# Norm statistics with tokens on partitions, and a spread by products with the identity

## The chip, the cores and the metric

The kernel runs on one core of one Trainium2 chip. The metric is device time in microseconds (us). A core has TensorE (PE, with PEld its weight loads), VectorE (DVE), ScalarE (ACT), GpSimd (POOL) and the queue of transfers on SyncE (SP). An array of SBUF or PSUM has 128 partitions; "128x512" is partitions by elements.

## The reference, cut to what matters

A network of two layers on 512 tokens of 1024 channels. Layer 0 mixes with an SSD (four groups of 512 channels, each normed by itself), layer 1 with an S5; each layer then has a convolved feed-forward part and a per-layer embedding.

```python
def rmsnorm(x, w):
    xf = xf * lax.rsqrt(jnp.mean(xf * xf, axis=-1, keepdims=True) + NORM_EPS)
    return (xf * w.astype(jnp.float32)).astype(x.dtype)

# in ssd_mixer, after the scan and the gate with z:
    yg = y.reshape(bsz, seq, SSD_GROUPS, SSD_D_INNER // SSD_GROUPS)
    yg = yg * lax.rsqrt(jnp.mean(yg * yg, axis=-1, keepdims=True) + NORM_EPS)
    y = yg.reshape(bsz, seq, SSD_D_INNER) * norm_w.astype(jnp.float32)
    return (y @ w_out).astype(u.dtype)

def conv_ffn(u, w_up, conv_w, conv_b, w_down):
    h = dwconv_centred(u @ w_up, conv_w, conv_b)
    return ((jax.nn.silu(h[..., :FFN_HIDDEN]) * h[..., FFN_HIDDEN:]) @ w_down).astype(u.dtype)

def per_layer_embed(h, p_i, norm_w, w_gate, w_proj):
    gate = jax.nn.sigmoid(rmsnorm(h, norm_w) @ w_gate)
    return ((p_i @ w_proj) * gate).astype(h.dtype)

for i in range(DEPTH):                                   # DEPTH = 2
    u = rmsnorm(h, mix_norm_w[i])
    h = h + (ssd_mixer(u, ...) if i == 0 else s5_mixer(u, ...))
    h = h + conv_ffn(rmsnorm(h, ffn_norm_w[i]), ...)
    h = h + per_layer_embed(h, p[i], ple_norm_w[i], ...)
return rmsnorm(h, final_norm_w)
```

## The kernel before, in words

All data lie with channels on partitions and the 512 tokens along the row, so `h` is eight tiles of 128x512. Each engine has a program written out by hand, in its own order; semaphores alone tie the programs together, and nothing is reordered later.

**Products.** A weight is streamed in units of 128x1024. SP loads a unit into `w_raw` (two buffers, free again when the unit before last has been split), ACT copies it rounded into `w_hi` (`hi_to`, L1048), DVE writes the remainder into `w_lo` (`lo_to`, L1496). Moving data are split alike (`uh`, `ul`). `product` on PE (L2127) takes one unit: sixteen products with `w_hi` (L2142 with the high part of the data, L2143 with the low one), then, where a caller hands one in, a function `amid`, then eight products with `w_lo` (L2152). The result gathers in `ring`, banks of PSUM. `hi_to(n)` and `lo_to(n)` stand in the programs of ACT and DVE where the splitting of all units up to n is to be done.

**Norms.** Ten norms need the sum of squares over channels for each token.

- g0 to g3 are those of the SSD groups, four tiles each. ACT squares a tile into one of two buffers `sq`, POOL adds the first three (`add_group_squares`, into `var`), and PE multiplies `var` and the fourth by a matrix of ones (`group_square`, L2230), so that `pe_s`, a bank of PSUM, holds the sum 128 times over, 128x512. DVE scales (L1793, into `var`), ACT takes the root, DVE the reciprocal into `ytmp` (L1798), and DVE multiplies y by the norm's weight and `ytmp` (L1807, into `zs`); ACT and DVE then split the result (`yh_last`, `yl_last` for g3). DVE's program puts the next weight units (`lo_to`) between the reciprocal and the products of y.
- r1 to r6 are those of the model, eight tiles: r1 feeds the feed-forward part of layer 0, r2 the embedding of layer 0, r3 the S5, r4 and r5 the feed-forward part and the embedding of layer 1, r6 is the final norm. POOL adds tiles 0 to 5 (`add_square`, L801, `ADDS` = 5 sums), PE multiplies `var` and tiles 6 and 7 by the ones (`add_square`, L2155: L2161 and L2163). `rstd_of` on DVE (L1514) scales, then splits one more weight unit where it is handed one (r2, r5), and takes the reciprocal into `rstd`, 128x512 in SBUF. ACT's `std` is the root between. For r1, r2, r4 and r5 the products of PE run on the data without the factor; DVE multiplies by `rstd` where it takes the results out of `ring` (L2003 `cin`, L2091 `cc`, the gate of the embedding). For r3 DVE multiplies `h` by it (L1947, `u5`).
- r6 has its tokens on partitions: blocks of 128x128 of `var` and `sq` are the weights of products with one column of ones (L2582), which gives 128x4 in `pe_s`; scale, root and reciprocal work on 128x4 (`token_var`, `token_rstd`, L2111 to L2113, ACT L1479).

**Around the norms.** In g0 to g2 PE runs on from the sums to the projections of the next group (`xbc`), in g3 to the output products (`out_product`), which end with the normed y. In r2 and r5 PE's sums stand behind the first of the gate's products, in r1 and r4 behind the first of the up products. In r3 they stand ahead of the S5 stage, whose tables DVE had worked on (L1855 to L1895) and in which PE makes kernels (`kernels`, `kernel0`, L2386 to L2398), transposes (L2371) and drives (`drive`, L2435). `keep_clock` (L2355) is a helper that lets PE work on nothing of use while it waits. PE's products with fp32 operands are recorded as two passes each.

## Time and profile before

| | |
|---|---|
| time, median of 3 runs | 1581.02 us (1573.71, 1581.02, 1581.02) |
| the profiled execution: span of its work | 1569.1 us |
| PE busy | 1511.6 us (96%), 7531 instructions |
| PE weight loads | 1233.8 us (79%) |
| DVE busy | 1167.6 us (74%), 1370 instructions |
| ACT busy | 729.8 us (47%) |
| POOL busy | 201.7 us (13%) |
| HBM traffic | 126 GB/s over the span |

The runs are timed from outside. The page and the trace are of one execution, and its own time is the span, from the first instruction to the last. Positions are in us from its start. A share of the span says how long an engine worked, not that something waited for it; which engine sets the end at a place is read from the waits there.

### The profile page before, as it was taken

How to read it: one execution, taken by the hardware profiler on the slowest of the kernel's cores; microseconds unless marked ns; L12 is line 12 of the kernel's file. 1: busy time of each engine (PE TensorE's matmuls, PEld its weight loads, DVE VectorE, ACT ScalarE, POOL GpSimd, SP SyncE). 2: the span in 40 equal slices, each digit the busy share in tenths (PEclk: the TensorE clock that was granted, in tenths of full speed). 3: DMA queues.
4: the chain of work that ended last, by engine and by line, in shares of the span. 5: the costliest groups of instructions: out<-in, count | busy, mean ns of one | idle time of the engine just before them, and what ended most of it. 6: DMA issues, size and time to landing. Idle time of an engine off the chain costs nothing.

```text
span 1569.1 us, 20564 instructions
## 1 busy us (share of the span) xinstructions
PE 1511.6 (96%) x7531; PEld 1233.8 (79%) x7531; DVE 1167.6 (74%) x1370; ACT 729.8 (47%) x1112; POOL 201.7 (13%) x221
## 2 busy tenths in 40 slices
PE   7998999999989999999999989999999999999998
PEld 5866777687668788888877779998888888888887
DVE  6787678668787999978998968976676666753354
ACT  4663545445645455234447341434365555532244
POOL 0355011020124800000012110001000000000001
PEclk9999999999999999999999997999999999999999
DMA  4614225144226334543445498932333333322232
GB/s 124 199 58 124 68 90 166 41 148 134 68 68 124 104 122 139 192 151 121 137 150 182 172 324 247 295 92 95 95 94 93 105 96 94 111 93 97 82 94 87
DMA packets 192234, 199.02 MB, mean 127 GB/s; under 512 B 47886, under 2 KB 178526, under 8 KB 188062
## 3 DMA queue, kind: packets, MB, share of 16 engines
q1 hardware_dynamic: 184510, 192.76, 38.9%
q10 hardware_dynamic: 7648, 5.25, 1.1%
q8 instruction: 47, 0.77, 0.2%
q14 instruction: 29, 0.24, 0.0%
HBM read 169.47 MB, written 28.51 MB: 126 GB/s over the span
## 4 chain that ended last, share of the span: by engine, by line
PE 74%; DVE 13%; issue 5%; DMA 4%; ACT 3%; SPq 1%; POOL 0%; DVEq 0%; ACTq 0%; POOLq 0%
PE ring L2142 21%; PE ring L2152 21%; PE ring L2143 21%; PE pe_s L2435 2%; DVE w_lo L1496 2%; PE ring L2415 1%; DVE cc L1622 1%; DMA w_raw<-in_ssd_w_out 1%; PE pe_e L2371 1%; PE pe_s L2425 1%; DVE cc L2014 1%; DVE zs L1807 1%; DMA w_raw<-in_ffn_w_down 1%; ACT w_hi L1048 1%; PE ring L2293 1%
## 5 line engine op out<-in xcount | busy, mean ns | idle before, releaser
L2142 PE MATMUL ring<-uh,w_hi 128*128 128x512 f32 (+1 forms) x1160 | 459.0, 396 | 11.2 <-ACT w_hi L1048 5.2
L2143 PE MATMUL ring<-ul,w_hi 128*128 128x512 f32 (+1 forms) x1160 | 453.5, 391 | 0.0
L1048 ACT ACTIVATE w_hi<-w_raw 128x1024 fp32r<-128x1024 f32 (+1 forms) x233 | 239.4, 1028 | 425.1 <-PE ring L2143 328.7
L1496 DVE TENSOR_TENSOR w_lo<-w_raw,w_hi 128x1024 fp32r<-128x1024 f32 (+1 forms) x233 | 278.9, 1198 | 157.5 <-PE ring L2152 123.8
L2152 PE MATMUL ring<-uh,w_lo 128*128 128x512 f32 (+1 forms) x1160 | 288.4, 391 | 4.2 <-DVE w_lo L1496 4.2
L2142 PEld LDWEIGHTS ring<-uh,w_hi 128*128 128x128 f32 (+1 forms) x1160 | 218.5, 188 | 64.3 <-issue 11.8
L2152 PEld LDWEIGHTS ring<-uh,w_lo 128*128 128x128 f32 (+1 forms) x1160 | 218.4, 188 | 50.9 <-DVE w_lo L1496 5.3
L2143 PEld LDWEIGHTS ring<-ul,w_hi 128*128 128x128 f32 (+1 forms) x1160 | 218.5, 188 | 46.4 <-issue 1.7
L2142 PE MATMUL ring<-gh,w_hi 128*128 128x512 f32 x480 | 187.8, 391 | 4.7 <-ACT w_hi L1048 3.5
L2143 PE MATMUL ring<-gl,w_hi 128*128 128x512 f32 x480 | 187.1, 390 | 0.0
L2014 DVE SCALAR_TENSOR_TENSOR cc<-cin,par,cc 128x512 f32<-128x512 f32 x176 | 131.9, 811 | 1.0 <-ACT cc L1416 1.0
L2003 DVE TENSOR_TENSOR cin<-ring,rstd 128x512 f32<-128x512 f32 x88 | 56.6, 685 | 89.8 <-PE ring L2152 89.8
L2152 PE MATMUL ring<-gh,w_lo 128*128 128x512 f32 x480 | 119.4, 390 | 0.7 <-DVE w_lo L1496 0.7
L2142 PEld LDWEIGHTS ring<-gh,w_hi 128*128 128x128 f32 x480 | 90.2, 188 | 25.4 <-ACT w_hi L1048 5.1
L1416 ACT ACTIVATE cc<-cin,par 128x512 f32<-128x512 f32 x88 | 67.1, 809 | 84.2 <-DVE cin L2003 84.2
L2152 PEld LDWEIGHTS ring<-gh,w_lo 128*128 128x128 f32 x480 | 90.1, 188 | 19.7 <-DVE w_lo L1496 1.2
L2143 PEld LDWEIGHTS ring<-gl,w_hi 128*128 128x128 f32 x480 | 90.2, 188 | 18.4
L809 POOL TENSOR_TENSOR var<-sq 128x512 f32<-128x512 f32 x6 | 9.4, 1562 | 547.1 <-ACT sq L1064 547.1
L1622 DVE SCALAR_TENSOR_TENSOR cc<-ring,par,cc 128x510 f32<-128x510 f32 (+1 forms) x96 | 64.1, 739 | 0.3 <-ACT cc L1130 0.3
L813 POOL TENSOR_TENSOR var<-var,sq 128x512 f32<-128x512 f32 x24 | 39.2, 1635 | 150.8 <-ACT sq L1064 149.0
L1064 ACT ACTIVATE sq<-h 128x512 f32<-128x512 f32 x48 | 29.8, 625 | 39.8 <-DVE h L2101 16.8
L984 POOL TENSOR_SCALAR_AFFINE_SELECT fwd<-fwd 128x1024 f32<-128x1024 f32 x16 | 18.4, 1152 | 211.3 <-DMA bwd<-log_decays 151.2
(342 smaller groups left out, 2009.1 us busy)
## 6 DMA issues: line engine op xcount, KB each, us to landing
w_raw<-in_ffn_w_up SPq DMA_DIRECT2D x88, 512.0 KB, 3.5
w_raw<-in_ffn_w_down SPq DMA_DIRECT2D x40, 512.0 KB, 3.5
w_raw<-in_ssd_w_in SPq DMA_DIRECT2D x32, 512.0 KB, 4.2
s_tables<-tab SPq DMA_DIRECT2D x16, 1024.0 KB, 5.0
slot<-s_tables SPq DMA_DIRECT2D x16, 1024.0 KB, 7.5
fwd<-log_decays SPq DMA_DIRECT2D x16, 512.0 KB, 5.4
w_raw<-in_ssd_w_out SPq DMA_DIRECT2D x16, 512.0 KB, 3.5
w_raw<-in_ple_w_gate SPq DMA_DIRECT2D x16, 512.0 KB, 3.5
```

The costliest lines, as they stand in the source:

```text
L813: pool.tensor_tensor(var[:], var[:], sq[:, m % 2, :], ALU.add).then_inc(sq_add, 1)
L1048: act.activation(w_hi[u % 2][:, 0:n], w_raw[:, u % 2, 0:n], ACT.Copy).then_inc(hi_done, 1)
L1064: act.activation(sq[:, m % 2, :], h[:, m, :], ACT.Square).then_inc(sq_done, 1)
L1416: act.activation(cc[:, 2 * half + j, :], cin[:, j, 1:1 + SEQ], ACT.Identity, scale=dcol(i * 2 + (C_FCW + c)), bias=dcol(i * 2 + (C_FCB + 2 ...
L1496: dve.tensor_tensor(w_lo[u % 2][:, 0:n], w_raw[:, u % 2, 0:n], w_hi[u % 2][:, 0:n].bitcast(F32), ALU.subtract).then_inc(lo_done, 1)
L1622: op = dve.scalar_tensor_tensor(out=cc[:, q % 4, a:b], in0=bank(T[("xbc", g)] + 2 * i + j)[:, a + shift:b + shift], scalar=col(C_CONVW + ( ...
L2003: dve.tensor_tensor(cin[:, j, 2:2 + SEQ], bank(t + 2 * half + j), rstd[:], ALU.mult).then_inc(evac, 1)
L2014: dve.scalar_tensor_tensor(out=cc[:, 2 * half + j, :], in0=cin[:, j, 1 + tap:1 + tap + SEQ], scalar=dcol(i * 2 + (C_FCW + c)), in1=cc[:, 2 ...
L2142: pe.matmul(o, wh[:, k, c], rh[:, k0 + k, :], start=first and k == 0, stop=False)
L2143: mm_ = pe.matmul(o, wh[:, k, c], rl[:, k0 + k, :], start=False, stop=False)
L2152: mm_ = pe.matmul(o, wl[:, k, c], rh[:, k0 + k, :], start=False, stop=last and k == nk - 1)
L2435: mm_ = pe.matmul(pe_s[:, NCH * g:NCH * g + NCH], slots[b % 4][:, 1, at:at + P], xs[:, a, g, :], start=False, stop=a == 1, skip_group_chec ...
```

## The change

For nine norms the sums go the way of r6. `token_sum` multiplies four blocks of a tile, as weights, by one column of ones; scale, root and reciprocal work on `token_var` and `token_rstd`, 128x4. Then `spread` brings the factor back to 128x512: four products, whose weights are a column of `token_rstd` read 128 times over and whose moving data are the identity, write into `pe_s`. g0 to g3 and r3 read the factor there, in PSUM; for r1, r2, r4 and r5 ACT copies it into `rstd` (`take_rstd`).

POOL adds one tile more in r1, r2, r4 and r5 (`ON_PE` = 1: tiles 0 to 6, PE sums `var` and tile 7); r3 and r6 stay at tiles 0 to 5. The spread is placed in PE's program: for g0 to g2 in the middle (`amid`) of a unit of the next group's projection (for g0 the fourth, for g1 and g2 the second), for g3 between two output products, for r3 behind `kernels(0)`, for r1, r2, r4 and r5 in the middle of the second unit. In g3 the reciprocal now comes ahead of `take_out`, DVE's last fetch of the group before. `square_sums` stands where the second half of `add_square` stood.

```diff
-        ADDS = KD - 3
+        ON_PE = {r: 2 if r in (3, 6) else 1 for r in range(1, 7)}
+        def adds(r):
+            return sum(KD - 1 - ON_PE[q] for q in range(1, r + 1))
+        def sums(r):
+            return sum(1 + ON_PE[q] for q in range(1, r + 1))
...
POOL add_square
-                elif 2 <= m < KD - 2:
+                elif 2 <= m < KD - ON_PE[r]:
...
ACT
             def std(r):
-                act.wait_ge(var_done, r)
-                act.activation(var[:], var[:], ACT.Sqrt).then_inc(std_done, 1)
+                act.wait_ge(var_done, GROUPS + r)
+                act.activation(t_var[:], t_var[:], ACT.Sqrt).then_inc(std_done, 1)
+            def take_rstd(r):
+                act.wait_ge(rstd_full, GROUPS + r)
+                act.activation(rstd[:], pe_s[:], ACT.Copy).then_inc(rstd_done, 1)
...
DVE
             def rstd_of(r, unit=-1):
-                dve.wait_ge(sq_used, 3 * r)
-                dve.tensor_scalar(var[:], pe_s[:], 1.0 / D, EPS, ALU.mult, ALU.add).then_inc(var_done, 1)
+                dve.wait_ge(sq_used, sums(r))
+                dve.tensor_scalar(t_var[:], pe_s[:, 0:SB], 1.0 / D, EPS, ALU.mult, ALU.add).then_inc(var_done, 1)
                 lo_to(unit)
-                dve.wait_ge(std_done, r)
-                dve.reciprocal(rstd[:], var[:]).then_inc(rstd_done, 1)
-                dve.wait_ge(rstd_done, r)
+                dve.wait_ge(std_done, GROUPS + r)
+                dve.reciprocal(t_rstd[:], t_var[:]).then_inc(token_rstd_done, 1)
...
+                dve.wait_ge(std_done, g + 1)
+                dve.reciprocal(t_rstd[:], t_var[:]).then_inc(token_rstd_done, 1)
                 if g == GROUPS - 1:
                     take_out(g - 1, 2)
-                dve.wait_ge(gstd, g + 1)
-                dve.reciprocal(ytmp[:], var[:]).then_inc(grstd, 1)
-                dve.wait_ge(grstd, g + 1)
...
+                dve.wait_ge(rstd_full, g + 1)
                 for m in range(GT):
-                                             in1=ytmp[:], op0=ALU.mult, op1=ALU.mult).then_inc(yn_done, 1)
+                                             in1=pe_s[:], op0=ALU.mult, op1=ALU.mult).then_inc(yn_done, 1)
...
PE
+            def token_sum(src, first, last):
+                for b in range(SB):
+                    mm_ = pe.matmul(pe_s[:, b:b + 1], src[:, b * P:(b + 1) * P], ones[:, 0:1], start=first and b == 0,
+                                    stop=last, skip_group_check=True)
+                return mm_
+            def spread():
+                for b in range(SB):
+                    mm_ = pe.matmul(pe_s[:, b * P:(b + 1) * P], t_rstd[:, b:b + 1].to_broadcast([P, P]), eye[:],
+                                    start=True, stop=True)
+                return mm_
...
+            def spread_rstd(r):
+                pe.wait_ge(token_rstd_done, GROUPS + r)
+                spread().then_inc(rstd_full, 1)
...
                 def xbc_product(g, i, kg):
+                    spreads = g and (i, kg) == ((1, 1) if g == 1 else (0, 1))
                     product(U[("xbc", g)] + 2 * i + kg, T[("xbc", g)] + 2 * i, 4, 4 * kg, uh0, ul0, first=kg == 0,
-                            last=kg == 1)
+                            last=kg == 1, amid=(lambda: spread_group(g - 1)) if spreads else None)
...
             out_product(GROUPS - 2, 2, amid=lambda: group_square(GROUPS - 1, GT - 1))
+            spread_group(GROUPS - 1)
             out_product(GROUPS - 2, 3)
...
                     kernels(0)
+                    spread_rstd(3)
                     kernel0()
...
-                                first=kk == 0, last=kk == 1)
+                                first=kk == 0, last=kk == 1,
+                                amid=(lambda: spread_rstd(r + 1)) if (i, kg) == (0, 1) else None)
                         if (i, kg) == (0, 0):
-                            add_square(r + 1, KD - 2)
-                            add_square(r + 1, KD - 1)
+                            square_sums(r + 1)
```

How PE's program stands at r2, the gate of layer 0, before: the last part of the first unit, the sums, and the second unit, whose middle rows alternate.

```order
L2152 MATMUL ring<-uh,w_lo 128x512 [waits w_lo_done]
L2152 MATMUL ring<-uh,w_lo 128x512 x7
L2161 MATMUL pe_s<-var,ones 128x512 [waits square_added]
L2163 MATMUL pe_s<-sq,ones 128x512 [waits square_done] x2
L2142 MATMUL ring<-uh,w_hi 128x512 [waits tile_evacuated,w_hi_done,u_lo_done]
L2143 MATMUL ring<-ul,w_hi 128x512
...
L2152 MATMUL ring<-uh,w_lo 128x512 [waits w_lo_done]
L2152 MATMUL ring<-uh,w_lo 128x512 x7
```

The same place after the change:

```order
L2171 MATMUL ring<-uh,w_lo 128x512 [waits w_lo_done]
L2171 MATMUL ring<-uh,w_lo 128x512 x7
L2177 MATMUL pe_s<-ones,var 128x1 [waits rstd_done,square_added]
L2177 MATMUL pe_s<-ones,var 128x1 x3
L2177 MATMUL pe_s<-ones,sq 128x1 [waits square_done]
L2177 MATMUL pe_s<-ones,sq 128x1 x3
...
L2184 MATMUL pe_s<-eye,token_rstd 128x128 [waits token_rstd_done]
L2184 MATMUL pe_s<-eye,token_rstd 128x128 x3
L2171 MATMUL ring<-uh,w_lo 128x512 [waits w_lo_done]
L2171 MATMUL ring<-uh,w_lo 128x512 x7
```

The sums keep their place between the units; the spread stands inside the second unit, ahead of its products with `w_lo`, and waits for the reciprocal.

DVE's program at the same norm, before:

```order
L1517 TENSOR_SCALAR var<-pe_s 128x512 [waits square_summed]
L1496 TENSOR_TENSOR w_lo<-w_raw,w_hi 128x1024 [waits unit_done,w_hi_done]
L1520 RECIPROCAL rstd<-var 128x512 [waits std_done]
L1496 TENSOR_TENSOR w_lo<-w_raw,w_hi 128x1024 [waits unit_done,w_hi_done,rstd_done]
L1855 TENSOR_TENSOR tab<-ct,ptw 128x1024 [waits table0_saved]
```

And after:

```order
L1536 TENSOR_SCALAR token_var<-pe_s 128x4 [waits square_summed]
L1515 TENSOR_TENSOR w_lo<-w_raw,w_hi 128x1024 [waits unit_done,w_hi_done]
L1539 RECIPROCAL token_rstd<-token_var 128x4 [waits token_std_done]
L1515 TENSOR_TENSOR w_lo<-w_raw,w_hi 128x1024 [waits unit_done,w_hi_done]
L1873 TENSOR_TENSOR tab<-ct,ptw 128x1024 [waits table0_saved]
```

The reciprocal keeps its place behind a weight remainder; its size falls from 128x512 to 128x4.

POOL's program from the end of r3 to r4, before; the memsets between are of the S5 stage.

```order
L809 TENSOR_TENSOR var<-sq 128x512 [waits rstd_done,square_done]
L813 TENSOR_TENSOR var<-var,sq 128x512 [waits square_added,square_done] x4
L1026 MEMSET bqm 128x1024 [waits unit_done]
...
L809 TENSOR_TENSOR var<-sq 128x512 [waits rstd_done,square_done]
L813 TENSOR_TENSOR var<-var,sq 128x512 [waits square_added,square_done] x4
```

After:

```order
L819 TENSOR_TENSOR var<-sq 128x512 [waits square_summed,square_done]
L823 TENSOR_TENSOR var<-var,sq 128x512 [waits square_added,square_done] x4
L1036 MEMSET bqm 128x1024 [waits unit_done]
...
L819 TENSOR_TENSOR var<-sq 128x512 [waits square_summed,square_done]
L823 TENSOR_TENSOR var<-var,sq 128x512 [waits square_added,square_done] x5
```

At r4 one sum more stands on POOL, the one with tile 6, and PE's first sum waits for it.

## Rows read from the trace of the kernel before

**Rows 1.** The page, the chain that ended last, shares of the span by engine

```profile
PE 74%; DVE 13%; issue 5%; DMA 4%; ACT 3%; SPq 1%; POOL 0%; DVEq 0%; ACTq 0%; POOLq 0%
```

**Rows 2.** The chain in order of time: start, length in us, what

```profile
237.39 0.86 PE pe_s L2234 x2
...
932.57 2.23 PE ring L2355 x20
950.22 6.94 PE pe_s L2435 x32
...
1558.53 1.92 PE pe_s L2582 x16
```

**Rows 3.** Timeline at r6: start, us busy, instruction, [idle before, released by]

```profile
1560.48 0.16 DVE L2111 TENSOR_SCALAR token_var<-pe_s 128x4 f32<-128x4 f32 x1 [1.31 <-PE pe_s L2582]
1560.67 0.20 ACT L1479 ACTIVATE token_var<-token_var 128x4 f32<-128x4 f32 x1 [0.33 <-DVE token_var L2111]
1560.91 0.18 DVE L2113 RECIPROCAL token_rstd<-token_var 128x4 f32<-128x4 f32 x1 [0.27 <-ACT token_var L1479]
```

**Rows 4.** The chain in order of time, at g1

```profile
240.53 3.37 DVE ytmp L1798
...
246.04 2.65 DVE zs L1807 x4
```

**Rows 5.** Timeline of DVE at g0

```profile
143.17 1.34 DVE L1496 TENSOR_TENSOR w_lo<-w_raw,w_hi 128x1024 fp32r<-128x1024 f32 x1 [1.40 <-PE ring L2152]
```

**Rows 6.** Timeline of PE behind g1

```profile
250.36 0.50 PE L2142 MATMUL ring<-uh,w_hi 128*128 128x512 f32 x1 [0.32 <-ACT w_hi L1048]
...
257.64 0.47 PE L2142 MATMUL ring<-uh,w_hi 128*128 128x512 f32 x1 [1.54 <-DVE cc L1622]
```

**Rows 7.** Timeline at r2, and PE's next wait behind it

```profile
863.78 1.98 PE L2152 MATMUL ring<-uh,w_lo 128*128 128x512 f32 x8
864.21 1.23 DVE L1496 TENSOR_TENSOR w_lo<-w_raw,w_hi 128x1024 fp32r<-128x1024 f32 x1 [2.42 <-ACT w_hi L1048]
...
869.22 1.98 PE L2152 MATMUL ring<-uh,w_lo 128*128 128x512 f32 x8
872.14 1.28 DVE L2091 TENSOR_TENSOR cc<-ring,rstd 128x512 f32<-128x512 f32 x2
...
885.97 3.49 PE L2152 MATMUL ring<-uh,w_lo 128*128 128x512 f32 x8 [2.99 <-DVE w_lo L1496]
```

**Rows 8.** Timeline of ACT and PE at g3

```profile
449.21 1.06 ACT L1048 ACTIVATE w_hi<-w_raw 128x1024 fp32r<-128x1024 f32 x1 [4.17 <-PE ring L2143]
...
453.60 0.47 PE L2142 MATMUL ring<-yh_last,w_hi 128*128 128x512 f32 x1 [2.67 <-DVE yl_last L1811]
```

**Rows 9.** Timeline at r3 and at the first S5 products

```profile
915.55 3.09 PE L2163 MATMUL pe_s<-sq,ones 128*128 128x512 f32 x4 [3.44 <-ACT sq L1064]
...
938.41 1.23 DVE L1895 TENSOR_TENSOR ct<-ring,erot 128x1024 f32<-128x1024 f32 x1 [5.58 <-PE ring L2415]
```

**Rows 10.** One line's instructions: count, ns (least/median/most), when, shape

```profile
L1680 DVE SCALAR_TENSOR_TENSOR xT<-xT,d_col,pe_e x11: 737/740/749, 114.4 to 438.3; 128x512 f32<-128x512 f32 x11
...
L1807 DVE SCALAR_TENSOR_TENSOR zs<-xT,par,ytmp x16: 739/746/1576, 149.7 to 452.1; 128x512 f32<-128x512 f32 x16
```

**Rows 11.** Timeline of POOL, ACT and PE at r4

```profile
1117.28 3.11 POOL L813 TENSOR_TENSOR var<-var,sq 128x512 f32<-128x512 f32 x2 [18.65 <-ACT sq L1064]
...
1138.34 0.63 ACT L1064 ACTIVATE sq<-h 128x512 f32<-128x512 f32 x1 [2.79 <-DVE h L1983]
1138.71 1.02 PE L2161 MATMUL pe_s<-var,ones 128*128 128x512 f32 x2
```

**Rows 12.** Windows: stretch, length, busy of PE PEld DVE ACT POOL, clock, DMA, GB/s

```profile
452.00:456.00 4.00, 2.40 (x9) 1.50 (x10) 4.00 (x7) 1.45 (x3) 0.00 (x0) 1.00 0.00 2
886.00:892.00 6.00, 6.00 (x20) 4.91 (x21) 5.97 (x7) 2.15 (x4) 2.26 (x2) 0.75 0.80 287
950.00:986.00 36.00, 35.78 (x278) 34.67 (x278) 31.77 (x33) 8.92 (x18) 0.00 (x0) 0.72 0.87 277
```

More of the change, by code:

```diff
@@ L1004, in _ @@
                 add_group_squares(g)
-            for m in range(1, KD - 2):
+            for m in range(1, KD):
                 add_square(1, m)
             pool.wait_ge(unit_done, U[("out", GROUPS - 1)] + 4)
-            pool.wait_ge(sq_add, ADDS)
+            pool.wait_ge(sq_add, adds(1))
             s5_order(ptw, lambda rows, a: v5[rows, LC * a:LC * a + LC, :], ptw_done, (1.0, -1.0))
@@ L1018, in _ @@
                 s5_turns(n)
-            for m in range(1, KD - 2):
+            for m in range(1, KD):
                 add_square(2, m)
@@ L1022, in _ @@
                     s5_turns(5 + m // 2)
-            for m in range(1, KD - 2):
+            for m in range(1, KD):
                 add_square(3, m)
@@ L1033, in _ @@
             for r in (4, 5, 6):
-                for m in range(1, KD - 2):
+                for m in range(1, KD):
                     add_square(r, m)
```

115 lines of the change are left out of this document (56 added, 59 removed).

## The prediction, made before the changed kernel ran

> **What bounds the kernel now.** I read the chain of work that ended last first [rows 1]: TensorE (PE) carries 74% of it, VectorE (DVE) 13%. So work added to PE costs its full price nearly everywhere, and work taken from DVE pays only in the few stretches in which PE stands still for DVE. The norms lie at ten places. I call the four of the SSD mixer g0 to g3 and the six of the model r1 to r6 (r3 feeds the S5 mixer, r6 is the final norm, which has tokens on partitions already). I then went through the ten in order of time, at each asking which wait ends last there.
>
> **Prices, old and new.** Before, a sum over channels is a product of the ones with a 128x512 tile, 0.86 us each (two passes [rows 2]): two for each g (1.73), three for each r (2.58). After, a tile is summed by four products with one moving column. The final norm does this already: eight such products took 1.92 us, so four cost 0.96. A g then costs 1.92 (+0.19). For r1, r2, r4 and r5 GpSimd (POOL) adds one tile more, which leaves two tiles, 1.92 (-0.66). New on PE is the spread: four products 128x128 with the identity. The fillers with the same shape and type took 2.23 us for 20 recorded passes; four fp32 products are eight passes, so 0.89. PE thus pays +1.08 for a g and +0.23 for r1, r2, r4, r5, if it waits for nothing. Bounds: if thin passes ran no faster than the 128x64 ones at the slow clock (6.94 us for 32, 0.22 each [rows 2]), four cost 1.74; below, a sum cannot take less than the 0.86 it replaces by much, as the weights are loaded anew for each block.
>
> From the end of the sums to the reciprocal the final norm needs 0.64 us: scale 0.16, root 0.20, reciprocal 0.18 and the hand-overs [rows 3]. The old reciprocal on 128x512 alone is 3.37 [rows 4], and scale and root were as wide. So some 4 us fall off each norm's chain on DVE and ScalarE (ACT). What is next late there is the spread on PE, since nobody can use the factor before it.
>
> **g0.** What sets the end here starts with the DVE weight rest at 143.17, which waited 1.40 us for PE [rows 5]; from it the work runs on over DVE and ACT to the next weights. The old reciprocal ended before that and DVE stood idle, so nothing is gained; the sums and the spread lie ahead of that hand-over: +1.08.
>
> **g1 and g2.** Here DVE binds: behind the reciprocal at 240.53 stand the weight rest, the scaled y at 246.04 and a convolution [rows 4], and PE waits 0.32 and 1.54 us for what they feed [rows 6]; in g2 the same rows stand 108 us later, with 0.26 and 1.54. After, the weight rest finds DVE free early, and the scaled y may start when the spread is done: the sums end at 237.39 + 1.92 = 239.31, the first part of a weight unit, sixteen of its 24 products, is two thirds of its period of 5.44 (869.22 less 863.78 [rows 7]), 3.63, the spread 0.89, together 243.85, that is 2.2 us ahead of 246.04. DVE then reaches its hand-over near 255.4, PE its own need for it at 257.64 - 1.54 - 0.32 + 1.08 = 256.86. So PE is the late one: it loses both waits (1.86 and 1.80) and pays 1.08, -0.78 and -0.72, taken as -0.75 and -0.70 for hand-overs.
>
> **g3.** PE waits 2.67 us at 453.60 for the last group's y [rows 8]. Without the reciprocal DVE could have y ready that much sooner, but ACT stands in front: in its program the next weight copy (449.21) comes ahead of the copies of y, and it waits for PE's products, which are 1.08 later. So 450.29 plus the copy 1.06, a copy of y and its rest, each some 0.65 (a 128x512 step, as the scaled y's 2.65 for four), and hand-overs: PE goes on at 452.8. That is -0.8; bounds -1.6 (no ACT wait) and +0.3 (the wait stays).
>
> **r1.** No wait near it that DVE sets: +0.23. POOL's extra sum and ACT's new copy of the factor (0.6 us, as its other PSUM copies) fall into waits of both.
>
> **r2.** This is the place where the change adds a wait. On DVE the rest of the next weight unit stands between variance and reciprocal, before and after. It starts at 864.21, because ACT and ahead of it the weights' DMA were late, and ends at 865.44 [rows 7]. Before, only DVE's own work needed the reciprocal. After, PE's spread stands in the middle of the second gate product and needs it at 863.78 - 0.66 = 863.12, but it is there at 865.66 (0.18 and hand-overs later): PE waits 2.54 us, and behind it stand all gate products. The third, which the first gate tiles on DVE wait for, ends at 865.66 + 0.89 + 1.81 + 5.44 = 873.80, so these tiles move from 872.14 to 873.84, +1.7. From there DVE has no gap until PE's wait of 2.99 at 885.97, so the 1.7 goes through and PE's wait shrinks. The 3.37 us of the reciprocal, gone too, only become an idle wait of DVE. Taken: +1.7; bounds +1.0 (if the table work later absorbs some) and +3.4 (PE's clock falls after the new wait).
>
> **r3.** All three tiles are summed as before, right after a 3.44 us idle, at the slow clock: 3.09 us then [rows 9], sixteen passes at 0.22 now, 3.47: +0.38. Then the spread, 0.89, ahead of the S5 products. The normed input comes 1.9 us sooner, but DVE waits 5.58 us for PE's first drive products [rows 9], so that gains nothing, and PE is +1.25 late (bounds 0.4, if a wait further on hides the spread, and 1.4).
>
> DVE now reads the factor from PSUM in g0 to g3 and r3. The rows show no price: a 128x512 product with an operand in PSUM took 740 ns, the scaled y with the factor in SBUF 746 ns [rows 10]. The Trainium skill ("VectorE: DVE Perf Modes", section Rules for kernel authors and the errata table) says to copy to SBUF first where many operations follow, and puts 62 cycles more on a PSUM source, about 65 ns by its 0.96 GHz, an estimate from that page; only the four of g0 are on the path, so the sum would be +0.26 us higher by it. The trace disagrees, and I take the rows.
>
> **r4.** ACT squares tile 6 at 1138.34 and PE comes to the sums at 1138.71 [rows 11]. Before, PE took that tile itself and began with POOL's finished sum. After, POOL must add tile 6 first: 1138.97 plus 1.56 (half of 3.11 for two [rows 11]) is 1140.5. PE waits 1.8 us, sums until 1142.45 in place of 1141.29 and adds the spread: +2.05. Bounds +1.8 and, with a clock fall, +3.75. In r1, r2 and r5 tile 6 is squared over 3 us ahead of PE, which covers the extra sum.
>
> **r5.** The order on DVE is that of r2, but the weight rest there waits only for ACT's copy, which stands behind the root in ACT's program and not for a DMA; the root comes sooner, so the rest does, and the spread finds its factor: +0.23. r6 is unchanged.
>
> **Sum.** 1.08 - 0.75 - 0.70 - 0.80 + 0.23 + 1.70 + 1.25 + 2.05 + 0.23 = +4.3 us. The profiled execution's span of 1569.1 becomes 1573.4. The runs shown lie at two levels, 4.6 and 11.9 us above that span; the median is at the upper, so I predict 1581.0 + 4.3 = 1585.3, written 1585. The sum of the lower bounds is near +1, of the upper ones near +9.
>
> **Rivals.** First, slower by more than a measurement can tell (0.5%, 7.9 us; the same bound holds for faster): PE's clock. The trace shows both outcomes of a wait of this size: after 2.99 us idle the granted clock over the next 6 us was 0.75, so half speed (1.2 GHz) for part of it, after 2.67 us idle it stayed at 1.00 (2.4 GHz) [rows 12]. If it falls after the new waits of r2 and r4, each costs about 1.7 (1.0 less 0.75 of 6 us is 1.5), and the sum is +7.7; if the slow stretch of the S5 mixer, which holds the 6.94 us row and more than half of whose 36 us ran at half speed (granted 0.72 [rows 12]), grows by a like amount, it passes 8: 1590. The mechanism decides if PE truly stops at both places for about 2 us. "TensorE: Matmul & The Clock Gate", section HAM oscillation, of the Trainium skill says that waits between bursts of products throw the array back to half speed; by it this rival would be the likeliest. The trace agrees at one of the two places, so I do not make it so.
>
> Second, faster: the removed DVE time goes through. If POOL's add and the weight rest are no obstacle (r2 and r4 at +0.2 each) and g3 gains its full 1.6, the sum is near 0; with the S5 stretch, which loses clock after a 2 us wait for DVE, staying fast, DVE's idle time in that stretch (36 less 31.77 us [rows 12]) could go, some 4 us, and as much again in the PE time of the same stretch once DVE is ahead: -8, 1573. Against it: PE has no slack behind r2 and r4, and nothing in the change speeds DVE up inside S5.
>
> Third, the change moves nothing: sums and roots become short, but each gain is taken by PE's extra 9 spreads: 0 to +2, 1582. That lies within my forecast's side of no difference.
>
> **Chances.** Forecast and third rival, within 0.5%: 0.68. Clock rival and like sums, slower by over 0.5%: 0.20. Faster by over 0.5%: 0.12. The range holds the bounds and most of the two outer cases, and the two levels at which the runs lie: 1574 to 1592.
>
> **What would show it.** After: the reciprocal rows near 0.18 us at nine places; no 1.54 us PE wait in g1 and g2; a PE wait of 2.5 us ahead of the spread in r2, put down to the reciprocal on DVE, and 1.8 us ahead of the sums in r4, put down to POOL; the first drive products of S5 about 1.2 us later within their stage. I am wrong if r2 or r4 shows no wait, if the granted clock falls at either, or if the slow stretch in S5 changes its length by several us.

## The result and the profile after

The changed kernel took 1592.03 us (median of 4 runs, 1590.65 to 1596.30) where the kernel before, with one run more, took 1577.37: ratio 1.011, 95% interval 1.0077 to 1.0144. It is slower by 12 to 23 us, outside the +1 to +9 that I had summed. Run again on another chip, with 11 runs of the kernel before beside it, the ratio was 1.0124 (1.0100 to 1.0148).

The page after: busy time of each engine, and the chain that ended last by engine ([rows 1] before).

```profile
span 1590.0 us, 20943 instructions
...
PE 1532.2 (96%) x7709; PEld 1255.3 (79%) x7709; DVE 1135.0 (71%) x1370; ACT 728.0 (46%) x1116; POOL 209.0 (13%) x225
...
PE 76%; DVE 10%; issue 4%; DMA 4%; ACT 3%; SPq 1%; POOL 0%; DVEq 0%; ACTq 0%; POOLq 0%
```

DVE lost 33 us of work, as the change means it to, and its share of the chain fell from 13% to 10%; PE's busy time grew by 20.6, about as much as the span (20.9). To see where, I compared when the same product starts in both traces (positions in us of the trace before):

| stretch | PE later by |
|---|---|
| SSD, g0 to g3 and r1 | about 0.2 us |
| up and down products of layer 0 (487 to 845) | 2.8 |
| r2 and the rest of the gate | 1.3 |
| r3 and S5 | 9.9 |
| glu products | 0.8 |
| r4 | 2.05 |
| products of layer 1 | 3.6 |
| r5 to the end | 0.2 |

Two of these rows lie where the change has nothing: inside the long product stages PE loses time evenly. The windows view of the same 100 us of layer 1 in both kernels (columns as in [rows 12]; the number behind PE is its products), first before:

```profile
1200.00:1300.00 100.00, 100.00 (x443) 82.89 (x442) 68.88 (x94) 55.79 (x64) 0.00 (x0) 1.00 0.30 95
```

The same stretch after:

```profile
1200.00:1300.00 100.00, 100.00 (x439) 82.05 (x438) 69.73 (x95) 55.55 (x64) 0.00 (x0) 1.00 0.31 95
```

PE is busy for all of it at the full clock, and yet 439 products fit in place of 443. From start to start (mean over 1170 to 1500 us, where nothing waits) a product takes 228.9 ns in place of 226.7. The trace has 5400 products of 512 columns into `ring`, so this alone makes up to 5400 x 2.2 ns = 11.9 us.

The timeline after, at the places the prediction went through. First g1, where the wait of 1.54 us ([rows 6]) is gone; then g3 and r2.

```profile
240.01 0.18 DVE L1814 RECIPROCAL token_rstd<-token_var 128x4 f32<-128x4 f32 x1 [0.27 <-ACT token_var L1251]
...
243.17 1.05 PE L2184 MATMUL pe_s<-eye,token_rstd 128*128 128x128 f32 x8
...
244.26 2.72 DVE L1825 SCALAR_TENSOR_TENSOR zs<-xT,par,pe_s 128x512 f32<-128x512 f32 x4 [2.07 <-PE pe_s L2184]
...
443.01 3.40 PE L2171 MATMUL ring<-yh,w_lo 128*128 128x512 f32 x8
...
453.53 0.47 PE L2161 MATMUL ring<-yh_last,w_hi 128*128 128x512 f32 x1 [0.71 <-DVE yl_last L1829]
...
868.18 0.17 DVE L1539 RECIPROCAL token_rstd<-token_var 128x4 f32<-128x4 f32 x1
868.40 1.16 PE L2184 MATMUL pe_s<-eye,token_rstd 128*128 128x128 f32 x8 [1.24 <-DVE token_rstd L1539]
```

The scaled y starts at 244.26, 1.8 us earlier than in [rows 4]. At g3 PE waits 0.71 and not 2.67 us ([rows 8]), but the eight products behind the sums take 3.40 us (2.0 at the full clock, [rows 7]). At r2 PE does wait for the reciprocal. Then r3 and r4:

```profile
921.85 3.57 PE L2177 MATMUL pe_s<-ones,sq 128*128 128x1 f32 x16 [5.45 <-ACT sq L1076]
925.35 1.95 PE L2432 MATMUL pe_y<-slot,bqm 128*32 128x128 f32 x32
927.23 2.08 PE L2184 MATMUL pe_s<-eye,token_rstd 128*128 128x128 f32 x8
929.24 1.88 PE L2444 MATMUL ring<-ct,bq 128*32 128x32 f32 x128
...
935.95 0.66 PE L2432 MATMUL pe_y<-slot,bqm 128*32 128x128 f32 x14 [1.64 <-issue]
...
1155.63 1.05 PE L2177 MATMUL pe_s<-ones,var 128*128 128x1 f32 x8 [1.59 <-POOL var L823]
```

The window behind g3's sums, before the change:

```profile
442.00:447.00 5.00, 5.00 (x20) 3.48 (x19) 2.17 (x4) 1.66 (x2) 0.00 (x0) 1.00 0.02 3
```

The same window after it, and the one at r3:

```profile
442.00:447.00 5.00, 5.00 (x23) 4.33 (x23) 0.90 (x3) 0.44 (x2) 0.00 (x0) 0.66 0.00 0
918.00:932.00 14.00, 10.15 (x192) 9.36 (x192) 6.16 (x12) 5.93 (x11) 0.16 (x2) 0.63 0.88 338
```

Behind g3's sums the granted clock is 0.66 although PE is busy for 5.00 of 5.00 us; in the kernel before it is 1.00. Ahead of these sums PE stands for POOL in both, 1.69 us before and 1.77 after, so that wait is not what differs. At r3 half clock (1.2 GHz) lasts 10.2 us by the trace's record of the clock, where it lasted 3.4 before. So there were two things to explain that stood in no step: an even loss of 1% in products that the change doesn't touch, and a clock that falls while PE works.

### The profile page after: what moved, and what is told of

Read it like the earlier page. It is cut to its first block, busy times and chain, and to the rows that moved or that the text cites. A ratio compares the mean times of both kernels' runs of the same rounds, so it can differ in the third digit from the quotient of the medians.

```text
span 1590.0 us, 20943 instructions
## 1 busy us (share of the span) xinstructions
PE 1532.2 (96%) x7709; PEld 1255.3 (79%) x7709; DVE 1135.0 (71%) x1370; ACT 728.0 (46%) x1116; POOL 209.0 (13%) x225
## 4 chain that ended last, share of the span: by engine, by line
PE 76%; DVE 10%; issue 4%; DMA 4%; ACT 3%; SPq 1%; POOL 0%; DVEq 0%; ACTq 0%; POOLq 0%
PE ring L2161 22%; PE ring L2171 22%; PE ring L2162 21%; PE pe_s L2481 2%; DVE w_lo L1515 1%; PE pe_s L2177 1%; PE ring L2461 1%; DMA w_raw<-in_ssd_w_out 1%; DVE cc L2035 1%; PE pe_e L2417 1%; ACT w_hi L1058 1%; PE pe_s L2471 1%; DMA w_raw<-in_ffn_w_down 1%; PE ring L2341 1%; DVE cc L1640 1%
## 5 line engine op out<-in xcount | busy, mean ns | idle before, releaser
L823 POOL TENSOR_TENSOR var<-var,sq 128x512 f32<-128x512 f32 x28 | 47.3, 1691 | 209.0 <-ACT sq L1076 207.2
```

Of the source, the lines that this page charges most:

```text
L823: pool.tensor_tensor(var[:], var[:], sq[:, m % 2, :], ALU.add).then_inc(sq_add, 1)
```

## The experiments

All ratios are to the kernel before on the same chip, with 95% intervals; 1% is 15.8 us.

**The same kernel again (e1).** No edit.

> The changed kernel once more, beside the kernel before on the same chip. In its first trace the span is 20.9 us longer than in the trace of the kernel before, and three things make that up: full products start every 228.9 ns in place of 226.8 throughout (about 1%, some 8 us over the product stages), the stretch from r3 through S5 is 10 us longer, with 10.2 us of half clock at r3 in place of 3.4, and r4 costs 2 us. Theory A: the 1% belongs to the execution and not to the program; then this trace may show 226.8 ns, and the difference to the kernel before is about 12 us. Theory B: the 1% belongs to the changed program; then 228.9 ns stands here again and the difference is about 20 us.

Ratio 1.0124 (1.0100 to 1.0148), the period 228.9 ns again: theory B. Its span is 6.6 us longer than in the first trace, with 66.6 us of half clock in sum in place of 53.9. The clock's falls vary from run to run; the period does not.

```diff
 e2, e6: kernel before
         hvec = sb("hvec", [2 * HEADS, 4])
+        sb("shift", [P, 2 * SB])                 # e2: 32 bytes; e6: two slots, 64 bytes
 e5: changed kernel
-        hvec = sb("hvec", [2 * HEADS, 4])
-        t_var = sb("token_var", [P, SB])
-        t_rstd = sb("token_rstd", [P, SB])
+        small = sb("token_small", [P, 2 * SB])
+        hvec = small[0:2 * HEADS, 0:4]
+        t_var = t_rstd = small[:, SB:2 * SB]     # nothing else moves
```

> The kernel before with one edit: 32 bytes on each partition that nobody uses are laid where the change lays token_var and token_rstd, so that all later buffers in SBUF move as they do there. Theory B': the 1% in the products' period comes from where the moving data lie; then the period is 228.9 ns here and the kernel is about 8 us slower than before. Theory A: the period belongs to the execution, the ratio to the kernel before is 1.000 and the period here is that of the other traces of this chip.

> The kernel before with 64 unused bytes in the place where the change has its two small tiles (each takes a slot of 32 bytes), so that all later buffers lie exactly as in the changed kernel. Theory of the place: the period is 228.9 ns, as in the changed kernel and not 233.3 as with 32 bytes, and the kernel is 10 to 11 us slower than before (ratio 1.006 to 1.007). Rival: any shift costs alike; then the period is 233.3 and the ratio 1.018, as with 32 bytes.

> The changed kernel with token_var and token_rstd as one tile in the free half of hvec's 32 bytes, so that every other buffer lies where it lay before the change. Theory of the place: the moving data are at multiples of 128 bytes again, the full products start every 226.8 ns as before and not every 228.9, and 5400 recorded ones give 2.1 ns each, some 10 to 11 us less than the changed kernel: near 1583 beside 1574 of the kernel before, so a ratio of 1.004 to 1.007. What is left then is the cost of the change itself. Rival: the 1% comes from the change's program (its code, its semaphores); then the period stays at 228.9 and the time near 1594.

| kernel | period, ns | ratio |
|---|---|---|
| e2: before, data 32 bytes higher | 233.3 | 1.0179 (1.0150 to 1.0207) |
| e6: before, data 64 bytes higher | 228.9 | 1.0046 (1.0022 to 1.0071) |
| e5: changed, data in their old place | 226.7 | 1.0074 (1.0047 to 1.0100) |

Unused bytes alone bring the changed kernel's period, to the tenth of a nanosecond, and without them the changed kernel has the old one. The place costs 0.5% (0.46 by e6, 1.0124 less 1.0074 = 0.50 by e5). That is 7 to 8 us (3.5 to 11 by e6's interval), less than the 11.9 of the period times the count. That PE gives some of it back where it waits for others anyway fits this. The window of e2: 431 products.

```profile
1200.00:1300.00 100.00, 100.00 (x431) 80.31 (x430) 67.46 (x93) 54.29 (x62) 0.00 (x0) 1.00 0.31 94
```

What is left, 0.74% or 11.7 us, is what the change itself costs.

**What in the place matters (e15 to e18).** All are the kernel before with small arrays moved about, so that parts of the memory shift.

```diff
 e15: d_row (128 bytes) to the end of SBUF: data 128 bytes lower
 e16: d_col (64 bytes) to the end of SBUF:  data 64 bytes lower
 e17: d_col ahead of w_raw:                 weights 64 bytes higher, data in place
 e18: 64 unused bytes ahead of w_raw:       weights and data 64 bytes higher
```

> The kernel before with the 128 bytes of d_row at the end of SBUF, so that all later buffers lie 128 bytes lower, at multiples of 256. Theory that 128 bytes is where it ends: the period stays 226.8 ns and the ratio is 1.000 (0.998 to 1.002). Rival: every doubling gives some more (233.3, 228.9, 226.8 ns so far); then the period is 225 to 226 ns and the kernel 5 to 9 us faster.

> The kernel before with the 64 bytes of d_col at the end of SBUF: the moving data (uh, ul, gh, gl and all behind hvec) lie 64 bytes lower, the weights stay. If the data's place alone decides, the period differs from 226.8 ns here (228 to 234 by the other three places; 3 ns make 15 us over 5400 products), and moving the weights instead leaves it at 226.8.

> The kernel before with d_col's 64 bytes ahead of w_raw: the weight buffers, ones and the work buffers up to d_row lie 64 bytes higher, the moving data stay where they were. If the place of data against weights decides, the period is that of the kernel with the data 64 bytes lower; if the data's own place decides, it is 226.8 ns and the ratio to the kernel before 1.000.

> The kernel before with 64 unused bytes ahead of w_raw: weights, data and all between lie 64 bytes higher together. If the place of data against weights decides, the period is 226.8 ns and the ratio 1.000; if the data's own place decides, it is 228.9 ns, as with the data alone 64 bytes higher, and the ratio 1.005.

| kernel | data against weights | period, ns | ratio |
|---|---|---|---|
| e15 | -128 | 233.0 | 1.0126 (1.0095 to 1.0158) |
| e16 | -64 | 233.3 | 1.0223 (1.0204 to 1.0241) |
| e17 | -64 | 233.3 | 1.0168 (1.0135 to 1.0201) |
| e18 | 0 | 226.7 | 0.9999 (0.9977 to 1.0020) |

e15 refutes the rule I had by then, that a multiple of 128 bytes is good. e16 and e17 have the same period and e18 is at the old value: what decides is the distance between the data and the buffers ahead of them that e17 moved, the weights among them, and not where either lies. In time e16 and e17 differ by more than their intervals (four runs each), so the period is not all that the places change. The window of e17:

```profile
1200.00:1300.00 100.00, 100.00 (x430) 80.60 (x429) 65.17 (x88) 55.01 (x63) 0.00 (x0) 1.00 0.31 94
```

And that of e18, with 442 products in place of 430:

```profile
1200.00:1300.00 100.00, 100.00 (x442) 82.80 (x442) 68.85 (x93) 55.83 (x64) 0.00 (x0) 1.00 0.31 95
```

The Trainium skill ("SBUF — State Buffer", section Who interferes with whom) gives PE two independent read ports, one for moving data and one for weights, and says that PE never waits on anyone. The runs differ: with PE's work the same, its pace depends on that distance (226.7 to 233.3 ns). Which accesses meet there was not settled: e17 moves the work buffers between weights and data along with the weights, so the distance that counts may be that of either to the data.

**r3 put back (e3), and the two waits taken out (e4).** Both still with the data 64 bytes higher.

```diff
 e3: r3 as before the change: three products ones x 128x512, root and reciprocal
     on 128x512, no spread, u5 reads rstd
 e4:
-        ON_PE = {r: 2 if r in (3, 6) else 1 for r in range(1, 7)}
+        ON_PE = {r: 2 if r in (3, 4, 6) else 1 for r in range(1, 7)}
 rstd_of:
-                lo_to(unit)
                 dve.wait_ge(std_done, GROUPS + r)
                 dve.reciprocal(t_rstd[:], t_var[:]).then_inc(token_rstd_done, 1)
+                lo_to(unit)
```

> The changed kernel with r3 alone put back: three 128x512 products with the ones, scale, root and reciprocal on 128x512, no spread, u5 reads rstd in SBUF. Clock theory: sums of one column and the spread, taken at half clock, keep PE slow for 10.2 us at r3; put back, the half clock there lasts 3.4 us, the way from h to the first drives of S5 is some 4 to 5 us shorter, and the kernel is 5 to 8 us faster than the changed one. Rival (weights): the way is longer because the glu weights and slots land late, before r3's sums begin; then r3 put back gives no more than 1.5 us (the spread and the thinner sums by their prices).

> The changed kernel with two waits taken out: in r4 POOL adds tiles 0 to 5 and PE sums var and two tiles, as in r3; in r2 and r5 the reciprocal stands ahead of the weight remainder on DVE. By the theory of the two new waits PE's wait of 1.59 us in r4 and that of 1.24 us in r2 are gone; r4 gains 1.6 less 0.9 for the eight more thin products, r2 gains up to 1.2 unless PE's next wait for w_lo, 1.99 us, grows by as much. Sum: 0.7 to 2 us faster than the changed kernel. Rival: PE is held by what follows, and the gain is below 0.5 us.

Both came to 1.0103 (e3 1.0079 to 1.0127, e4 1.0076 to 1.0131) beside 1.0124: some 3 us each, with intervals that overlap that of 1.0124. For e3 that lies between what its theories gave; for e4 it is above the 0.7 to 2 us of its own, but neither gain is clear of noise. The trace of e4 told more than its time. Both waits are gone, and PE comes to r4's sums without a pause:

```profile
1145.89 1.99 PE L2171 MATMUL ring<-uh,w_lo 128*128 128x512 f32 x8
1147.72 0.95 PE L2177 MATMUL pe_s<-ones,var 128*128 128x1 f32 x8
1148.53 1.93 PE L2177 MATMUL pe_s<-ones,sq 128*128 128x1 f32 x16
1150.32 0.76 PE L2161 MATMUL ring<-uh,w_hi 128*128 128x512 f32 x1
```

PE was busy all the way, and from 1150.3 on the clock is at half for 3.4 us: a product of 512 columns takes 0.63 us and not 0.39. So it is not a wait that brings it down here, and what PE did just before were twelve products of one column (24 recorded passes). e10 and e11 test that by itself.

**Thin against wide products (e10, e11).** The kernel before, with useless products ahead of the sums of r1, r2, r4 and r5, overwritten at once.

```diff
                     pe.wait_ge(sq_add, ADDS * r)
+                    if r in (1, 2, 4, 5):
+                        for n in range(24):      # e10; e11: 3 x matmul(pe_s[:], ones[:], var[:])
+                            pe.matmul(pe_s[:, n % SB:n % SB + 1], var[:, block n % SB], ones[:, 0:1], ...)
```

> The kernel before with 24 products of one moving column each (six tile sums in the way of the changed kernel) ahead of the sums of r1, r2, r4 and r5; their results are overwritten at once, nothing else differs. Thin-product theory: the granted clock falls to half after them although PE does not stand still, as in the changed kernel at r4, at two to four of the four places, for 3.4 to 6.8 us each; the cost is 4 x 2.7 us for the products themselves and 1.7 to 3.4 us more for each fall: 15 to 20 us slower than before. Rival: the clock falls only where PE waits; then no half clock at the four places and 11 us slower.

> As with the 24 thin products, but 3 products of 512 moving columns ahead of the sums of r1, r2, r4 and r5, which take as long at the full clock (0.86 us each, 2.6 us). Thin-product theory: no fall of the clock at any of the four places, 10 us slower than before. Rival: any work put there that delays the rest brings the clock down as well; then the falls stand here too and both kernels cost the same.

e10: 1.0177 (1.0144 to 1.0211), 27.9 us slower. e11: 1.0062 (1.0038 to 1.0085), 9.8 us. In e11 the clock stays up at all four places; in e10 it falls at all four, for 3.4, 6.8, 10.2 and 3.4 us. At r4, the timeline of e10:

```profile
1156.46 1.98 PE L2152 MATMUL ring<-uh,w_lo 128*128 128x512 f32 x8
1158.27 7.46 PE L2163 MATMUL pe_s<-ones,var 128*128 128x1 f32 x48
1165.59 2.06 PE L2164 MATMUL pe_s<-var,ones 128*128 128x512 f32 x2
```

The window there, all of it without a pause of PE:

```profile
1158.00:1172.00 14.00, 14.00 (x60) 10.64 (x60) 4.33 (x5) 4.68 (x7) 0.00 (x0) 0.63 0.16 51
```

In e11, the timeline at the same place:

```profile
1146.29 2.73 PE L2163 MATMUL pe_s<-var,ones 128*128 128x512 f32 x6
1148.86 1.02 PE L2164 MATMUL pe_s<-var,ones 128*128 128x512 f32 x2
```

And the window, the clock at 1.00:

```profile
1146.00:1152.00 6.00, 6.00 (x17) 2.96 (x17) 3.99 (x5) 4.52 (x6) 0.00 (x0) 1.00 0.14 37
```

My forecast for e10, 15 to 20 us, was too low: I put 24 thin products at 2.7 us, but by [rows 2] (1.92 for eight) they are 5.8, and at r1 they took 5.41. So by four times 5.41 some 21.6 of the 27.9 us are the products themselves and some 6.3 the falls; at r4 they run at half clock in part (7.46), and so do the sums behind. It also means that e10 adds twice the time of e11, and twice the thin passes that e4 has at r4 (48 beside 24), which makes the pair weaker than it was meant to be; e4 above and e13 and e14 below don't have that fault. The Trainium skill ("TensorE: Matmul & The Clock Gate", section HAM oscillation) tells of the clock falling after waits between bursts of products. The runs add that it falls after thin products with no wait in front (14.00 of 14.00 us busy, granted 0.63).

**The same sums with 128 columns (e13).** If thin products are the cause, the cure is cheap: the aligned kernel, moving 128 columns of ones in place of one.

```diff
-                    mm_ = pe.matmul(pe_s[:, b:b + 1], src[:, b * P:(b + 1) * P], ones[:, 0:1], ...)
+                    mm_ = pe.matmul(pe_s[:, b * P:(b + 1) * P], src[:, b * P:(b + 1) * P], ones[:], ...)
...
-                dve.tensor_scalar(t_var[:], pe_s[:, 0:SB], ...)
+                dve.tensor_scalar(t_var[:], pe_s[:, 0:SB * P:P], ...)
```

> The aligned changed kernel, in which each of the four products of a tile sum moves 128 columns of ones in place of one; the sum then stands 128 times in a row, and scale reads one of them. By the spread's rows such four products take 0.9 us, as the thin ones. Thin-product theory: no half clock behind the sums of g0 (3.4 us at most, as before), g3 and r4, at r3 3.4 to 6.8 us and not 10 to 14; 4 to 8 us faster than the aligned kernel, ratio to the kernel before 1.002 to 1.005. Rival: the loss is in the waits and the spread; then the falls stay and the ratio stays at 1.007.

Ratio 1.0033 (1.0009 to 1.0056) beside 1.0074: 0.4 points, 6.5 us, as the thin-product theory had it. The two were timed on different chips and their intervals touch, so the size is rough (about 1 to 12 us). The waits stand as they were, the falls at g3 and r4 do not. The timeline of e13 at r4:

```profile
1154.72 1.16 PE L2177 MATMUL pe_s<-ones,var 128*128 128x128 f32 x8 [1.59 <-POOL var L823]
1155.72 1.06 PE L2177 MATMUL pe_s<-ones,sq 128*128 128x128 f32 x8
```

And the window around it:

```profile
1142.00:1162.00 20.00, 18.41 (x94) 15.38 (x93) 10.58 (x13) 7.76 (x12) 1.36 (x1) 1.00 0.27 85
```

The same wait for POOL, 1.59 us, and the clock at 1.00. At g0 it still falls (6.8 us, and 6.8 behind the next wait), and at r3 for 6.8 in place of 13.7. The cure is not quite free: at the full clock a tile's four products take 0.89 us from start to start, and 0.81 with one column.

All the traces together say it more firmly than the times. Ahead of g3's sums PE stands 1.6 to 1.8 us for POOL in every kernel; behind them the clock falls in each of the seven traces with one moving column, in none of the two with 128 (e13, e14) and in none of the eleven with the old 512. At r4 it falls in six of the seven (not in the first trace after) and in none of the others but e10.

**r3's wait filled (e7, e12).** Sixteen useless products 128x128 in r3's wait in the aligned changed kernel; thirteen in a kernel that has only g1 and g2 in the new way (e9, below).

```diff
+                    def turning():
+                        pe.wait_ge(evac, T["glu"])
+                        for _ in range(16):
+                            pe.matmul(bank(0)[:, 0:P], ones[:], eye[:], start=True, stop=True)
-                    square_sums(r + 2)
+                    square_sums(r + 2, turning)
```

> The aligned changed kernel with sixteen products ones times identity, of use to nobody, between the first sum of r3 and the two that wait for h. Clock theory: PE stands 3.4 to 5.5 us ahead of these sums and then runs thin products, and its clock is granted at half for 10.2 us; with PE kept at work the granted clock stays at 1.0 there, the sums, the kernel products and the spread take half their time, and the kernel is 2 to 4 us faster than the aligned one. Rival: the thin products alone bring the clock down, or DVE and the loads set the end there; then the gain is below 1 us.

> The kernel with g1 and g2 alone in the changed way, and 13 products ones times identity, of use to nobody, at r3 between the sum of var and the two sums that wait for h. Clock theory: the fall of 3.4 us behind that wait goes, the two sums take 1.9 us and not 3.1, the kernel products 1.1 and not 1.6, so 1.5 to 2 us faster than the same kernel without the fill. Rival: what PE gains it gives back in a wait on its own code (issue) in the same stretch, as in the filled changed kernel (2.13 us); then no gain.

e7: 1.0053 (1.0030 to 1.0076) beside 1.0074; e12: 1.0000 (0.9979 to 1.0021) beside 0.9994. Neither tells the forecast gain from none. In the traces the fill does what it should, and most of the gain is taken at the next step. The timeline of e7:

```profile
922.88 1.95 PE L2177 MATMUL pe_s<-ones,sq 128*128 128x1 f32 x16 [1.28 <-ACT sq L1076]
...
932.37 0.77 PE L2417 MATMUL pe_e<-eye,slot 128*128 128x128 f32 x5 [2.13 <-issue]
```

And that of e12:

```profile
917.14 1.98 PE L2175 MATMUL pe_s<-sq,ones 128*128 128x512 f32 x4 [2.23 <-ACT sq L1067]
...
925.17 0.35 PE L2431 MATMUL ring<-ct,bq 128*32 128x32 f32 x15 [3.86 <-issue]
```

The sums take 1.95 and not 3.57 us, but then PE waits with no releaser in the profile, 2.13 and 3.86 us, where the same kernels without the fill have 1.38 (e5) and 1.70 (e9). From the sums of the last tiles to the first drives PE takes 22.91 us in e7 and 23.54 in e5, 21.86 in e12 and 21.20 in e9. In e12 the DMA engines are busy for 0.99 of the stretch from 920 to 926, and one packet of the instruction queue lands in it. That PE's code comes late behind the table loads fits this; it was not tested.

**Only g1 and g2 (e9).** The kernel before, with these two in the changed way and every buffer in its place.

```diff
+        NEW = (1, 2)          # thin sums, 128x4, spread in unit (0, 1) of the next group
```

> The kernel before with g1 and g2 alone in the changed way (four thin products per tile, 128x4 for scale, root and reciprocal, the spread in the second unit behind), every buffer where it was; the other eight norms as before. Theory: these two are the only places where the change pays; in the trace of the changed kernel PE stood 1.16 us earlier behind g1 and 1.13 us behind g2 than it came in, measured against the kernel before. So 2.3 us faster than before, ratio 0.9985, and no half clock at g1 and g2. Rival: what PE gains there is waited off before the next group's sums (g3 waits for POOL), and the ratio is 1.000 or above.

0.9994 (0.9970 to 1.0018): undecided by time. In the trace PE gains 1.3 us at g1 and 1.2 at g2, no clock falls there, and 1.3 us of the 2.0 in hand go again at 452.5, where the clock falls at the wait for the last group's y. That wait (2.5 to 2.7 us) has such a fall at its end in seven of the eleven traces with the old sums at g3; in that of the kernel before it has none ([rows 12]).

**Mended (e8, e14).** e8 is e5 with the edits of e3 and e4; e14 has the 128 columns besides.

> The aligned changed kernel with r3 as before the change, r4 with two tiles on PE, and the reciprocal ahead of the weight remainder in r2 and r5. If the three costs found so far (about 10 us for the place, 4 us for r3, up to 4 us for the waits of r2 and r4) are separate and add up, it is 17 to 18 us faster than the changed kernel and within 3 us of the kernel before (ratio 0.998 to 1.003). Rival: the gains overlap (what r3 gives is the same clock that r4 gives), and the ratio stays above 1.004.

> The mended kernel (buffers in place, r3 as before, two tiles on PE in r4, reciprocal ahead of the weight remainder) with 128 moving columns in each tile sum. Thin-product theory: the falls of 6.8 us at g0, 3.4 at g3 and 3.4 at r4 go or shrink, 2 to 4 us faster than the mended kernel: ratio to the kernel before 0.998 to 1.000. Rival: those falls come from the waits near them; the ratio stays at 1.002.

e8: 1.0017 (0.9998 to 1.0036); e14: 0.9980 (0.9955 to 1.0006), median 1573.54. From e5 the mending of r2, r3 and r4 takes 0.57 points (9.0 us) off, and the 128 columns some 0.37 more (e8 and e14 were timed on different chips). By the ratios e14 lies 1.4 points, some 22 us, under the changed kernel, and it is no worse than the kernel before; that it beats that one is not shown.

At r4 these two are the cleanest pair: PE comes to the sums of three tiles without a pause in both, and only the moving columns differ. The window from the sums on, in e8:

```profile
1141.50:1149.50 8.00, 8.00 (x42) 6.86 (x41) 3.64 (x6) 4.49 (x7) 0.00 (x0) 0.79 0.26 82
```

And in e14:

```profile
1136.10:1144.10 8.00, 8.00 (x54) 7.20 (x53) 3.69 (x6) 5.02 (x8) 0.00 (x0) 1.00 0.27 85
```

PE is busy for 8.00 of 8.00 us in both. Behind the sums with one moving column the clock falls, behind those with 128 it does not.

## Why the prediction was wrong

**What was missed.** The sum of +4.3 had no term for where token_var and token_rstd lie. I read their move in the diff as a formality; it costs 7 to 8 us (3.5 to 11) in products that the change doesn't touch. And the step on prices took thin products at their own time alone. That time was right: in the trace after, a tile's four products take 0.8 to 0.9 us and the spread 0.8 (1161.19 to 1162.00 in r4, from start to start). What they do to the clock behind them was not in it. With the place undone (e5) the change costs 11.7 us (7.4 to 15.8); the sum said 4.3 with bounds of +1 to +9. Of these 11.7 us, some 6.5 go with the thin columns (e13). What is left then, 5.2 us (1.4 to 8.8), is near the 4.3 of the sum, but that agreement is luck in part, as the steps below missed both ways.

**The steps one by one.** Measured means the first trace after against the trace before, from where PE comes to a norm's sums to where it goes on behind them and the next wait.

- g0: +1.08 predicted, +0.9 measured at the end of PE's next wait: it came 0.68 us late to the sums, was 3.1 late at 141 (the clock fell for 6.8 us in place of 3.4), and 1.56 late when that wait ended, which shrank from 4.59 to 2.85. So the step held. At 162 the traces stand level all the same: before, the clock falls behind that wait for 3.4 us, after, it does not. Whether that belongs to the change is open: in e1, the same kernel with the same wait (2.87), the fall stands there and PE stays 1.54 late; it is missing in three of the seven traces with one moving column.
- g1 and g2: -0.75 and -0.70 predicted, about -1.2 each measured, by the mechanism named.
- g3: -0.80 predicted, +0.65 measured. The wait shrank by 1.96, more than I took; half clock behind the thin sums (3.4 us, so 1.7 lost) and the spread took more than that back.
- r1: +0.23 predicted, about +0.2 measured.
- r2: a wait of 2.54 us predicted, 1.24 measured. It costs 2.4 us by the end of the unit with sums and spread, but the next wait shrinks from 2.99 to 1.99 and the fall behind it, in [rows 12], does not come: +0.2 in place of +1.70. That missing fall is not shown to belong to the change: in e4 and e8 it stands, in e2 and e16, both with the old r2, it does not. e4 takes the wait away by the order on DVE alone.
- r3: +1.25 predicted, 6.5 us measured up to the S5 transposes. The squares come 1.9 us later, as a transfer of glu weights took longer (7.43 us in place of 5.97 on the chain). Sums, kernel products and spread at half clock cost 3.3 (the spread 2.01 us, not 0.89); then comes the wait of 1.64 for no shown cause (0.61 before). The step failed: I put the slow clock into the sums and had the spread at full speed. The other 3.5 us of the 9.9 are lost at one place inside S5. PE waits there for a transfer, which it did not do in the trace before, and the clock falls for 3.4 us behind it:

```profile
1027.46 2.00 PE L2471 MATMUL pe_s<-ul,tz 128*128 128x64 f32 x16 [1.82 <-DMA tz<-s_k]
```

At most the 3.3 us can be laid to the change. In e16, which leaves r3 as it was, PE waits 5.37 us for the squares (5.45 in the changed kernel, 3.44 in the first trace before), 1.35 with no releaser, and 1.82 for the same transfer. So the trace before happened to be a quick one here. e3, which puts r3 back, gains 3.3 by its ratio, though not clear of noise.
- r4: a wait of 1.8 us and +2.05 predicted, 1.59 and about +2 measured. In the other six traces with thin sums the clock falls here as well.
- r5: +0.23 predicted, about +0.15 measured.
- DVE reading the factor in PSUM: no price predicted from the rows, and none found. After, the scaled y takes 741 ns (746 before) and u5 1152 (1176). The 62 cycles of the Trainium skill ("VectorE: DVE Perf Modes", the errata table) do not show here.

**The rivals.** The clock rival gave 1590, near the time measured, but by another way. Its condition was a stop of PE at r2 and r4; in the first trace after, PE stops at both and the clock stays up, and it falls at g0, g3 and r3. The waits between bursts in the section that I quoted of the Trainium skill ("TensorE: Matmul & The Clock Gate", HAM oscillation) are longer than those of r2 and r4 here. And waits do not set the falls at g3 and r4 apart: e13 has the same waits as e5 without these falls, e4 and e8 have a fall at r4 without a wait. And 7 to 8 us of the time measured come from the place of the buffers, of which it knew nothing. The faster rival and that of no change fell with r3 and the place.

## What to carry to other kernels

When a small array is added ahead of large ones, look at a stretch that the change does not touch: if the same products come at another period there, it is the place, and unused bytes in the kernel before show it in one run. Lay new small tiles where they move nothing. Where a sum over partitions is turned so that tokens stand on partitions, let the products move 128 columns and not one: they take 0.89 us a tile here in place of 0.81, and at g3 and r4 the clock stays up for what follows. A root and reciprocal of 128x4 saves DVE much, but pays only where DVE is what PE waits for: two places of ten in this kernel.

## What the runs showed that I had not expected

The period of 128x512 products depends on the distance in SBUF between the moving data and the buffers ahead of them, weights and work buffers: 226.7 ns as it was, 228.9 with 64 bytes more, 233.3 with 32 more or 64 less, 233.0 with 128 less. The clock of PE falls after a row of one-column products with no pause in them (14.00 of 14.00 us busy, granted 0.63), and does not fall after 128-column products with a wait of 1.59 us in front (granted 1.00). And in a stretch with the DMA engines busy for 0.99 PE stood for 3.86 us with no releaser in the profile (e12). One trace of each kernel is thin ground for a stage like r3 and S5: its waits for transfers and the falls behind them come and go between traces of kernels that are the same there.
